# Residual and normed tokens of the first mixer and first feed-forward kept in DRAM as whole pieces, with the columns between macro tiles copied on the chip

## The edit

The macro tiles become 1366, 1366 and 1364 tokens, and the first mixer's pieces are those of the feed-forward (456, 456, 454; the last 452). `x1_d` and `x2_d` hold one row of 8 x 458 float32 a partition for each piece, stored and loaded as whole tiles with a column of margin at either side; `hn1_d` and `hn2_d` hold pieces without gaps. The normed columns just across a macro boundary are copied by VectorE: the left one from the macro tile before, the right one from `A_ends`. The x tiles of D's pieces 0, 1, 2 and 5 span one column past their piece: that column now comes by a DMA of its own, of one float32 for each of 128 x 8 rows. The loads of `C_hn` are six pieces instead of six blocks of 512.

```diff
-    x1_d = dscr("x1_d", [D, SEQ], F32)
-    x2_d = dscr("x2_d", [D, SEQ], F32)
+    x1_d = dscr("x1_d", [9, 128, 3712], F32)
+    x2_d = dscr("x2_d", [9, 128, 3712], F32)
...
-    hn1_d = dscr("hn1_d", [D, SEQ], BF16)
-    hn2_d = dscr("hn2_d", [D, SEQ], BF16)
+    hn1_d = dscr("hn1_d", [9, 128, 3840], BF16)
+    hn2_d = dscr("hn2_d", [6, 128, 3840], BF16)
+    def rows(d, i, w=458):
+        return d[i, :, 0:KC * w].rearrange("p (c t) -> p c t", c=KC)
...
 def f_load_xn(e, mi, j):
-            a, z = (0, 458, 914, m_sz[mi] + 2)[j:j + 2]
...
+            if j == 0:
+                e.wait_ge(b["s_halo"], 2 + 2 * mi)
+            e.dma_start(out=b["xn"][:, :, 1 + m0:1 + m0 + n], in_=rows(hn1_d, 3 * mi + j, n)).then_inc(b[f"s_xn{j}_in"], 16)
...
 def d_load_x(e, i):
             if i < 3:
-                e.dma_start(out=FB[1]["x"][i][:, :, 0:hi - lo], in_=fm(x2_d, lo, hi)).then_inc(d_x[i], 16)
+                n = hi - lo - 1
+                e.dma_start(out=FB[1]["x"][i][:, :, 0:1 + n], in_=rows(x2_d, i)[:, :, 0:1 + n]).then_inc(d_x[i], 16)
+                e.dma_start(out=FB[1]["x"][i][:, :, 1 + n:2 + n], in_=rows(x2_d, i + 1)[:, :, 1:2], allow_slow_non_contiguous=True).then_inc(d_x[i], 16)
                 return
...
+            n = PIECES[i]
+            if hi - lo == n:
+                e.dma_start(out=D_xs[:], in_=rows(x2_d, i)).then_inc(d_xs, 16)
+                return
...
 def f_load_x(e, li, mi, j):
-                e.dma_start(out=b["x"][j][:, :, 0:n], in_=fm(x1_d, m_t0[mi] + m0, m_t0[mi] + m0 + n)).then_inc(b[f"s_x{j}_in"], 16)
+                e.dma_start(out=b["x"][j][:], in_=rows(x1_d, 3 * mi + j)).then_inc(b[f"s_x{j}_in"], 16)
...
 def f_store(e, li, mi, j):
-                    e.dma_start(out=fm(hn2_d, t0, t0 + n), in_=b["sq"][j][:, :, 0:n]).then_inc(b[f"s_sq{j}_out"], 16)
-                e.dma_start(out=fm(x2_d, t0, t0 + n), in_=b["x"][j][:, :, 0:n]).then_inc(b[f"s_x{j}_out"], 16)
+                    e.dma_start(out=rows(hn2_d, i, n), in_=f_sq(0, mi, j)).then_inc(b[f"s_sq{j}_out"], 16)
+                e.dma_start(out=rows(x2_d, i), in_=b["x"][j][:]).then_inc(b[f"s_x{j}_out"], 16)
...
 def sp_F0(e):
-                        e.dma_start(out=C_hn[:, :, lo:hi], in_=fm(hn2_d, lo, hi)).then_inc(c_hn[n8], 16)
+                        e.dma_start(out=C_hn[:, :, a_t0[i]:a_t0[i + 1]], in_=rows(hn2_d, i, a_sz[i])).then_inc(c_hn[i], 16)
...
 def dve_A_norm2(e, i, cs):
+                if i in (3, 6):
+                    e.wait_ge(a_h, i + 1)
+                    e.tensor_copy(out=A_ends[:, :, i // 3 - 1:i // 3], in_=a_hn(i)[:, :, 0:1]).then_inc(a_end, 1)
...
 def dve_F(e, li):
-                if li == 1 and mi + 1 < NM:
                     e.tensor_copy(out=b["xn"][:, :, 0:1], in_=b["xn"][:, :, m_sz[mi]:m_sz[mi] + 1]).then_inc(b["s_halo"], 1)
+                if li == 0 and mi == 0:
+                    e.wait_ge(a_end, 2)
+                    e.tensor_copy(out=b["xn"][:, :, m_sz[1] + 1:m_sz[1] + 2], in_=A_ends[:, :, 1:2]).then_inc(b["s_halo"], 1)
...
 def dve_D_add(e, i, oc):
-                    e.wait_ge(d_x[i], 16)
+                    e.wait_ge(d_x[i], 32)
```

More of the change, by code:

```diff
@@ L26, in split_sizes, with f_pieces @@
     return [base + (1 if i < rem else 0) for i in range(n)]
+MACRO = (1366, 1366, 1364)
+def f_pieces(total):
+    return [(0, 456), (456, 456), (912, total - 912)]
+PIECES = [n for total in MACRO for _, n in f_pieces(total)]
 def pieces_of(total, maxn=512):
@@ L64, in build_program, with packed @@
     eb_d = dscr("eb_d", [128, 24, 256], BF16)
-    hn1_d = dscr("hn1_d", [D, SEQ], BF16)
-    hn2_d = dscr("hn2_d", [D, SEQ], BF16)
-    def fm(ap2d, lo, hi):
-        return ap2d[:, lo:hi].rearrange("(c p) t -> p c t", p=128)
+    hn1_d = dscr("hn1_d", [9, 128, 3840], BF16)
+    hn2_d = dscr("hn2_d", [6, 128, 3840], BF16)
+    def rows(d, i, w=458):
+        return d[i, :, 0:KC * w].rearrange("p (c t) -> p c t", c=KC)
+    def packed(t, w):
+        return t[:, :, :].rearrange("p c t -> p (c t)")[:, 0:KC * w].rearrange("p (c t) -> p c t", c=KC)
     NA = 9
-    a_sz = split_sizes(SEQ, NA)
+    a_sz = PIECES
     a_t0 = [sum(a_sz[:i]) for i in range(NA)]
@@ L78, in build_program @@
     NM = 3
-    m_sz = split_sizes(SEQ, NM)
+    m_sz = MACRO
     m_t0 = [sum(m_sz[:i]) for i in range(NM)]
@@ L83, in build_program @@
     PM = 458
-    def f_pieces(total):
-        return [(0, 456), (456, 456), (912, total - 912)]
     with contextlib.ExitStack() as gst:
@@ L106, in build_program @@
         s_vec, s_ini = sem("vec_in"), sem("ini")
+        A_ends = at(17728, "A_ends", [128, KC, 2], BF16)
         A_wci = at(18496, "A_wci", [128, 8, KC, 384], BF16)
@@ L125, in build_program @@
         a_wco = sem("A_wco_in")
-        a_sq, a_st, a_ln, a_rs, a_xn = (sem("A_" + n) for n in ("sq", "st", "ln", "rs", "xn"))
+        a_sq, a_st, a_ln, a_rs, a_xn, a_end = (sem("A_" + n) for n in ("sq", "st", "ln", "rs", "xn", "end"))
         a_pj, a_ce, a_zd, a_tp, a_t1, a_t2, a_yd, a_op, a_rd = (
@@ L187, in d_dup, with f_sq, a_hn @@
             return 1 if i in (1, 2) else 0
-        def packed(t, w):
-            return t[:, :, :].rearrange("p c t -> p (c t)")[:, 0:KC * w].rearrange("p (c t) -> p c t", c=KC)
         def d_tile(i):
             lo, hi = d_span(i)
-            return FB[1]["x"][i] if i < 3 else packed(D_xs, hi - lo)
+            return (FB[1]["x"][i] if i < 3 else D_xs)[:, :, 1:1 + hi - lo]
         def f_x(li, mi, j):
[L197 to L200, removed]
+            n = f_pieces(m_sz[mi])[j][1]
+            return FB[li]["x"][j][:, :, 1:1 + n]
+        def f_sq(li, mi, j):
+            n = f_pieces(m_sz[mi])[j][1]
+            k = norm_set(li, mi, j) if li == 0 else sq_set(li, mi, j)
+            return packed(FB[li]["sq"][k], n)
+        def a_hn(i):
+            return packed(A_h, a_sz[i])
         def d_xn(i):
@@ L230, in build_program @@
         C_a = ring(130368, 2, 16384, "C_acc", [128, SEQ], F32)
-        c_hn = [sem(f"C_hn{i}_in") for i in range(8)]
+        c_hn = [sem(f"C_hn{i}_in") for i in range(6)]
         c_w = [sem("C_w0_in"), sem("C_w1_in")]
@@ L342, in f_load_xn @@
             b = FB[0]
-            a, z = (0, 458, 914, m_sz[mi] + 2)[j:j + 2]
-            t = m_t0[mi] - 1
-            lo, hi = max(t + a, 0), min(t + z, SEQ)
+            m0, n = f_pieces(m_sz[mi])[j]
             if mi:
                 e.wait_ge(b["s_up"], 3 * FCH * mi)
[L348 to L353, removed]
+            if j == 0:
+                e.wait_ge(b["s_halo"], 2 + 2 * mi)
+            e.dma_start(out=b["xn"][:, :, 1 + m0:1 + m0 + n], in_=rows(hn1_d, 3 * mi + j, n)).then_inc(b[f"s_xn{j}_in"], 16)
         def f_load_w(e, li, kk):
@@ L364, in sp_A_store_h @@
             e.wait_ge(a_h, i + 1)
-            e.dma_start(out=fm(hn1_d, a_t0[i], a_t0[i] + a_sz[i]), in_=A_h[:, :, 0:a_sz[i]]).then_inc(a_ho, 16)
+            e.dma_start(out=rows(hn1_d, i, a_sz[i]), in_=a_hn(i)).then_inc(a_ho, 16)
         def d_load_x(e, i):
@@ L374, in d_load_x @@
                 e.wait_ge(d_h, i)
-            e.dma_start(out=d_tile(i), in_=fm(x2_d, lo, hi)).then_inc(d_xs, 16)
+            n = PIECES[i]
+            if hi - lo == n:
+                e.dma_start(out=D_xs[:], in_=rows(x2_d, i)).then_inc(d_xs, 16)
+                return
+            e.dma_start(out=D_xs[:, :, 0:1 + n], in_=rows(x2_d, i)[:, :, 0:1 + n]).then_inc(d_xs, 16)
+            e.dma_start(out=D_xs[:, :, 1 + n:2 + n], in_=rows(x2_d, i + 1)[:, :, 1:2], allow_slow_non_contiguous=True).then_inc(d_xs, 16)
         def d_load_ot(e, i):
@@ L391, in d_store_x @@
         def d_store_x(e, i):
-            lo, hi = d_span(i)
             e.wait_ge(d_ad, 8 * i + 8)
-            e.dma_start(out=x3_d[i - 3, :, 0:KC * (hi - lo)].rearrange("p (c t) -> p c t", c=KC), in_=d_tile(i)).then_inc(d_xo, 16)
+            e.dma_start(out=rows(x3_d, i - 3), in_=D_xs[:]).then_inc(d_xo, 16)
         def sp_A(e):
@@ L422, in sp_A @@
             for j in range(3):
-                e.wait_ge(a_ho, 16 * (j + 2))
+                e.wait_ge(a_ho, 16 * (j + 1))
                 f_load_xn(e, 0, j)
@@ L430, in f_load_x @@
             b = FB[li]
-            m0, n = f_pieces(m_sz[mi])[j]
             if mi:
@@ L436, in f_load_x @@
             if li == 0:
-                e.dma_start(out=b["x"][j][:, :, 0:n], in_=fm(x1_d, m_t0[mi] + m0, m_t0[mi] + m0 + n)).then_inc(b[f"s_x{j}_in"], 16)
+                e.dma_start(out=b["x"][j][:], in_=rows(x1_d, 3 * mi + j)).then_inc(b[f"s_x{j}_in"], 16)
             else:
-                i = 3 * mi + j
-                lo, hi = d_span(i)
                 e.wait_ge(d_xo, 16 * (3 * mi))
-                e.dma_start(out=f_x(1, mi, j), in_=x3_d[i - 3, :, 0:KC * (hi - lo)].rearrange("p (c t) -> p c t", c=KC)
-                            ).then_inc(b[f"s_x{j}_in"], 16)
+                e.dma_start(out=b["x"][j][:], in_=rows(x3_d, 3 * mi + j - 3)).then_inc(b[f"s_x{j}_in"], 16)
         def f_store(e, li, mi, j):
@@ L447, in f_store @@
             m0, n = f_pieces(m_sz[mi])[j]
```

(60 more changed lines are left out.)

3 lines of the change are left out of this document (1 added, 2 removed).

## The computation

```python
def conv_ffn(xn, w_up, conv_w, conv_b, w_down):
    g, u = jnp.split(xn @ w_up, 2, axis=-1)
    g = dwconv3(g, conv_w) + conv_b          # 3 taps over positions: one token either side
    return (jax.nn.silu(g) * u) @ w_down

for i in range(DEPTH):                       # DEPTH = 2
    h = rmsnorm(x, norm_w[i, 0])
    x = x + (short_conv_mixer(h, ...) if i == 0 else dilated_attention(h, ...))
    h = rmsnorm(x, norm_w[i, 1])
    x = x + conv_ffn(h, ffn_up[i], ffn_conv_w[i], ffn_conv_b[i], ffn_down[i])
return rmsnorm(x, final_norm)
```

## Baseline

| | |
|---|---|
| time, 2 runs | 3197.29 and 3212.24 us |
| profiled execution: its time, its span (slowest core) | 3201.6 us, 3200.0 us |
| spans of the 8 cores | 3183.5 to 3200.0 us |
| TensorE / VectorE / ScalarE / GpSimd busy | 97% / 56% / 37% / 16% |
| chain that ended last | PE 92%, DMA 4%, DVE 2% |
| DMA packets | 101779, of them 5008 under 512 B, 82960 under 2 KB |
| granted TensorE clock, 1160 to 1200 us and 2120 to 2140 us | 0.93 and 0.59 of full speed |
| TensorE busy, 2120 to 2140 us | 10.80 of 20 us |
| TensorE's waits for VectorE's adds into D's x tiles | 10.7 us in 5 |

### One profiled run, no edit

One profiled execution on the slowest core, in us unless ns is written; L12 is line 12 of the kernel. 1 busy time (PEld: TensorE's weight loads), 2 busy tenths in 40 slices (PEclk: granted clock), 3 DMA queues, 4 the chain that ended last, 5 costly groups with the idle time before them and its releaser, 6 DMA issues.

```text
span 3200.0 us, 53721 instructions; the slowest of 8 cores (3183.5 to 3200.0 us)
## 1 busy us (share of the span) xinstructions
PE 3103.5 (97%) x18776; PEld 1691.8 (53%) x18776; DVE 1803.3 (56%) x2739; ACT 1168.7 (37%) x1742; POOL 517.3 (16%) x712
## 2 busy tenths in 40 slices
PE   6999999999999989999999999978999999999997
PEld 3444444555455544556777777743555455545553
DVE  3676766661575156614575756557663486438632
ACT  2333333440443043303454545444441344124411
POOL 0000000000000000003666666661000000000000
PEclk9999999999999999999999999989999999999999
DMA  9476573664576469455010110042534455345422
GB/s 207 92 114 109 69 120 61 102 124 93 89 133 136 82 79 124 111 116 110 12 33 14 24 22 20 17 116 66 101 73 113 120 129 142 91 119 115 111 52 88
DMA packets 101779, 291.72 MB, mean 91 GB/s; under 512 B 5008, under 2 KB 82960, under 8 KB 86160
## 3 DMA queue, kind: packets, MB, share of 16 engines
q0 software_dynamic: 16224, 124.26, 22.7%
q1 hardware_dynamic: 75936, 147.24, 19.4%
q10 hardware_dynamic: 9360, 16.78, 2.9%
HBM read 329.69 MB, written 81.27 MB: 128 GB/s over the span
## 4 chain that ended last, share of the span: by engine, by line
PE 92%; DMA 4%; DVE 2%; issue 1%; ACT 1%; another core or an unknown queue 0%; DVEq 0%; POOL 0%; ACTq 0%; SPq 0%; POOLq 0%
PE bank L803 19%; PE bank L787 18%; PE bank L781 18%; PE bank L702 10%; PE bank L922 10%; PE bank L929 5%; PE bank L716 4%; PE bank L950 2%; PE bank L974 2%; PE bank L870 2%; DMA F_w<-ffn_up 1%; DMA A_wci<-conv_in 1%; PE bank L733 1%; DMA F_x<-x_d 1%; PE bank L663 0%
## 5 line engine op out<-in xcount | busy, mean ns | idle before, releaser
L781 PE MATMUL bank<-F_xn,F_w 128*128 128x458 bf16 (+2 forms) x3168 | 678.4, 357 | 14.1 <-DMA F_w<-ffn_up 9.5
L787 PE MATMUL bank<-F_xn,F_w 128*128 128x456 bf16 (+2 forms) x3168 | 677.3, 357 | 4.1 <-DVE F_a L1418 4.0
L803 PE MATMUL bank<-F_a,F_wd 128*128 128x456 bf16 (+2 forms) x3168 | 614.3, 355 | 0.0
L781 PEld LDWEIGHTS bank<-F_xn,F_w 128*128 128x128 bf16 x3168 | 310.0, 98 | 318.3 <-issue 19.8
L787 PEld LDWEIGHTS bank<-F_xn,F_w 128*128 128x128 bf16 x3168 | 309.5, 98 | 309.5 <-issue 11.1
L803 PEld LDWEIGHTS bank<-F_a,F_wd 128*128 128x128 bf16 x3168 | 308.7, 97 | 300.5
L1142 ACT ACTIVATE F_t<-F_t 128x456 f32<-128x456 f32 (+2 forms) x396 | 230.7, 583 | 642.3 <-DVE F_t L1429 642.1
L1418 DVE TENSOR_TENSOR F_a<-bank,F_t 128x456 bf16<-128x456 f32 (+2 forms) x396 | 250.5, 633 | 269.9 <-ACT F_t L1142 268.3
L1468 DVE TENSOR_TENSOR F_x<-bank,F_x 128x456 f32<-128x456 f32 x144 | 91.0, 632 | 487.4 <-PE bank L803 487.4
L922 PE MATMUL bank<-C_hn,C_w 128*128 128x512 bf16 x1536 | 360.7, 379 | 2.3 <-DVE C_kt L1523 2.3
L702 PE MATMUL bank<-A_xn,A_wci 128*128 128x457 bf16 (+1 forms) x1728 | 344.9, 359 | 3.3 <-DVE A_xn L1335 2.5
(11 more groups left out here) (96 smaller groups left out, 2306.2 us busy)
## 6 DMA issues: line engine op xcount, KB each, us to landing
F_w<-ffn_up POOLq DMA_DIRECT2D x66, 1024.0 KB, 10.6
F_wd<-ffn_down POOLq DMA_DIRECT2D x24, 1408.0 KB, 11.8
F_x<-x_d SPq DMA_DIRECT2D x10, 1824.0 KB, 17.2
A_x<-x_tiles SPq DMA_DIRECT2D x8, 1832.0 KB, 20.4
x_d<-A_x ACTq DMA_DIRECT2D x8, 1820.0 KB, 15.0
x_d<-F_x SPq DMA_DIRECT2D x6, 1824.0 KB, 22.7
out<-F_x SPq DMA_DIRECT2D x6, 1824.0 KB, 6.4
C_w<-attn_qkv POOLq DMA_DIRECT2D x12, 768.0 KB, 7.1
```

The costliest lines, as they stand in the source:

```text
L781: mm = e.matmul(bank[cu % 2][:, 0:n + 2], lhsT=w[:, c, q * 128:(q + 1) * 128], rhs=b["xn"][:, c, m0:m0 + n + 2], start=(c == 0), stop=(c = ...
L787: mm = e.matmul(bank[2 + cu % 2][:, 0:n], lhsT=w[:, c, (2 + q) * 128:(3 + q) * 128], rhs=b["xn"][:, c, 1 + m0:1 + m0 + n], start=(c == 0), ...
L803: mm = e.matmul(bank[DB[u % 3]][:, 0:n], lhsT=b["wd"][wn % 2][:, c, q * 128:(q + 1) * 128], rhs=b["a"][:, c, m0:m0 + n], start=(c == 0), s ...
```

## A guess before measuring

TensorE, busy 97% of the span, was taken to bound the kernel, so only its transfer waits count. 11 us gained at the boundary minus 4 us at D's entry made 7 us: 3198 us, 8 times in 10 between 3180 and 3214.

## Timing with the edit

New time over old: 0.9922, so faster.

The changed kernel takes 3184.43 us, the median of 11 runs, against 3209.77 us for the kernel before on the same chips: a ratio of 0.9922 (95% interval 0.9907 to 0.9937), 25.3 us less. Executions with a lower granted clock on one die (four cores) are left out of the ratios and of the experiments' times (without them the two medians are 3208.7 and 3182.7 us), and in the first four experiments spans are taken from cores with a mean granted clock of 0.988 or more, as on their chip pairs of cores lost some 28 us in most executions of every kernel.

The account below looks back on a forecast made before the run.

Parts of the forecast that it names:

- TensorE bounds the kernel and the change acts only where it waits for a transfer: Whole kernel: TensorE is busy 97% of the span, matrix work keeps its column count, so only transfer waits can shrink.
- The up weights at the boundary between the second and third macro tiles come in time: First feed-forward: waits of 9.5 us and 2.5 us under "issue" shrink, 10 us gained, 1 or 2 us for the clock.
- Because whole tiles need far fewer packets: Same boundary: 6240 packets of about 1.3 KB fill 57.5% of sixteen engines; whole-tile stores need far fewer, so queues drain sooner.
- Three column loads of tiny packets give 4 us back: Entry to stage D: three added loads of 1024 four-byte packets, about 6.3 us each, first tile 3 to 6 us later.
- Nothing else is on the path: Elsewhere: most rewritten transfers lie behind long enough projections, VectorE's column copies are hidden, other margin copies are off the path.
- The far side: Entry to D: column loads delay the first tile by 19 us, clock low, weights still late; about 3219 us, no chance given.
- the two terms: Gain of 11 us at the first feed-forward's second-to-third macro tile boundary, and 4 us given back at the entry to D.
- the first term: Up weights in time at the first feed-forward's second-to-third macro tile boundary, counted as 11 us gained.

Follow-up runs that it names:

- the first four experiments: Changed kernel with x2, hn2, or x1 and hn1 as rows again (ratios 0.9916, 0.9893, 0.9898); kernel before with new piece and macro tile sizes alone (0.9916).

## Review

### Why the prediction was right, and where its sizes were wrong

The prediction was 3198 us, 7 us less than before, within 3180 to 3214 us; the kernel took 3184.43 us, 25.3 us less than the kernel before at the same time (3209.77 us). The direction and the place were right, the sizes and half of the reason were not. The main cause of the gain is that the stores of x2 and hn2 no longer hold up the up weights at the boundary between the second and third macro tiles of the first feed-forward: with these two layouts alone put back the kernel took as long as before the change (ratio 0.9988, 0.9970 to 1.0006).

- *TensorE bounds the kernel and the change acts only where it waits for a transfer.* Right. It is busy for 97% of the span in both profiles, and the first feed-forward's stretch fell from 944.6 to 932.4 us on the mean core while its matmuls stayed as many.
- *The up weights at the boundary between the second and third macro tiles come in time, 10 us and 1 or 2 for the clock.* Right in its place. The eight cores waited 5.1 to 9.9 us for up weights there before the change and not at all after it, and 11.2 to 17.9 us with the layouts of x2 and hn2 put back. The size was too small. It was read from one core of one execution of 3201.6 us, where idle time was 12 us. That core's stretch in fact shrank by 15.4 us, as the granted clock was 0.93 and 0.94 around the waits and matmuls ran slower behind them; core 2's shrank by 19.3 us (951.9 to 932.6). The profiled executions of the two kernels differ by 16.3 us. Most of the rest, 8.2 us, is that this execution was faster than the median of the kernel before, whose runs took 3197 to 3218 us; the changed kernel's took 3182 to 3185. That the waits also made this spread fits these numbers, but no slower run of the kernel before was profiled.
- *Because whole tiles need far fewer packets.* Half right. With as many short packets as before, but with x2's pieces started at multiples of 32 bytes, the kernel took 3187.9 us (ratio 0.9929) and the wait was 0.4 us on one core. With whole pieces (one stretch of 14.7 KB a partition) started 24 bytes past such a multiple, as the slow rows of x2 are, it took 3188.6 us and nobody waited there. Short pieces at such bad starts cost 0.177 us of an engine a packet, at good ones 0.112 to 0.120; with the weights' own 36 to 38% only the former fill the engines. The hint lay in the profile before: one boundary earlier a store of x2 with as many packets landed in 21.1 us instead of 44.9, with hardly a wait.
- *Three column loads of tiny packets give 4 us back at the entry to D.* This term failed; it came out near nothing. The loads were charged 0.099 us of an engine a packet, the price of a packet of 1.8 KB; from the two traces they cost at most 49 us of an engine for 3072, 0.016 us each. From stage C's last projection to the landing of the first x tile, its column included, the mean core took 28.8 us before and 29.1 after. From that projection to the second feed-forward's first up-projection it took 85.9 us before and 87.6 after, but over the profiles of the experiments the five kernels with all three column loads took 85.2 to 87.6 us and the four without any 85.7 to 86.4, so a cost of the loads is not shown.
- *Nothing else is on the path.* Nearly. The first up-projection began 1.7 us earlier, at 508.3 us, but in four other kernels with the same first mixer it began at 508.5 to 511.2 us on the mean core, against 510.0 before the change, so this is not shown to come from the change. In the second feed-forward about 1 us was lost on the mean core: the output of its first macro tile is now stored with gaps in DRAM, landed in 20.4 us instead of 10.0, and up weights came 2.1 and 2.4 us late on two cores. With that output stored without gaps nobody waited.
- *The far side, with the first tile delayed by 19 us and the weights still late, at 3219 us.* It did not happen, and its sum is off: 3204.77 and 19 make 3224 us.

By the two profiles of core 0 the two terms were 15 us and nothing instead of 11 and minus 4, and the execution behind the first term was one of the faster ones. That the measured time lies inside the range is owed to the width of the range more than to the sum.

What stays open: whether it is the 32-byte start as such. The run that moved the rows also lengthened them from 16384 to 16512 bytes; the kernel before has fast and slow boundaries with one and the same row length, which speaks against the length, but no run changed it alone.

The Trainium skill, "DMA: Bandwidth & Descriptors", section "How a descriptor splits into AXI transactions", says that a piece which does not start at a multiple of 256 bytes costs extra bus beats. The trace agrees that a start can cost, but not with that size. By an estimate from that section the slow rows of x2, 88 to 152 bytes past such a multiple, pay 3 to 5 beats beside 57 for 1824 bytes, and the moved rows, 0 to 192 bytes past one, 0 to 6, which is about a beat apart on average. The trace has 0.177 us a packet against 0.112.

The Trainium skill, "DMA: Bandwidth & Descriptors", section "Rules for kernel authors", says that a transfer whose last dimension isn't contiguous becomes one descriptor for each element. The trace agrees: at the entry to D the packets under 512 bytes rose from 93 to 3255 with three loads of 1024 elements.

### What to carry to other kernels

Before a wait for a transfer is charged to that transfer, add up what the other queues take of the same engines: weights that need a third of them were late by 11 to 18 us when short stores filled the rest, and by 0 to 5 us with either of the two kinds of store alone. Where a store runs in short pieces, compare the same store at another place in the kernel; if it lands in half the time there, look at its start address as well as its layout. And a wait that differs from core to core and from run to run is worth more than the idle time in one profile: add the clock behind it, and see how far the profiled execution lies from the median.

### What the runs showed of the hardware that was not expected

- Stores of 1824 and 912 bytes a piece to DRAM took 0.177 us of an engine a packet when they started 24 (12 or 28) bytes past a multiple of 32, and 0.112 to 0.120 us when x2's started at one; x2's landed in 44.9 us and 19.7 to 21.1 us. With x2's alone in short pieces at bad starts they landed in 23.0 us. Whole pieces of 14.7 KB a partition landed in 11.1 and 11.8 us at either start.
- 3072 packets of four bytes into SBUF cost at most 0.016 us of an engine each beside 1828-byte ones, a sixth of the 0.099 us that the mix took before.
